# FFN weights kept as bf16 in DRAM: a hybrid decoder layer on eight cores

## What was changed

Two scratch tensors in DRAM, in bf16, take the weights. In the first sequence's second block (idx 22 to 43) SyncE writes each `wup` tile out once it has landed, and GpSimd's next fetch into that buffer waits for this store as well. At idx 44 SyncE writes the whole of `wdn` out in one DMA. From idx 52 of the first sequence, and from idx 5 of the second, SyncE fetches the `wup` tiles from the scratch, and in the second sequence also all of `wdn`; GpSimd no longer issues these. SyncE's program now follows `tail_order` too: its loads of `x` rows for the second sequence move from the first blocks of the FFN to the third and fourth (`ROWS_AT`), and its `y` stores stand at the steps of `STORE_AFTER`.

```diff
--- before.py
+++ after.py
@@ -199,6 +199,18 @@
     return at
 
 
+def up_kept(b, idx):
+
+    return idx >= 2 * NJ + 8 or b > 0 and idx >= NWU
+
+
+ROWS_AT = {2 * NJ + 3 + i: (0, i) for i in range(4)}
+ROWS_AT.update({2 * NJ + 10 + i: (1, i) for i in range(4)})
+ROWS_AT.update({2 * NJ + 17 + i: (2, i) for i in range(4)})
+ROWS_AT.update({3 * NJ + 12 + i: (3, i) for i in range(4)})
+STORE_AFTER = {("u", (tb + 1) * NJ + j): [4 * tb + i] for tb in range(3) for i, j in enumerate((3, 4, 5, 6))}
+STORE_AFTER.update({("d", 12 + i, 1): [11 + i] if i else [] for i in range(4)})
+STORE_AFTER[("d", 15, 1)] = [14, 15]
 LAST_HEAD = {2: [("wu", 0)], 14: [("ra", 0)], 22: [("ra", 1)], 34: [("ra", 2)], 36: [("t", 0)], 39: [("t", 1)]}
 for _j, _k in enumerate((10, 18, 30)):
     for _i in range(4):
@@ -563,6 +575,8 @@
     y_d = dram("y", [NSEQ, S, D], "ExternalOutput")
     scr_a = nc.dram_tensor("scr_acum", [3, 16, S], BF16).ap()
     scr_g = nc.dram_tensor("scr_gate", [2, NSEQ, 1024], F32).ap()
+    scr_u = nc.dram_tensor("scr_up", [NJ, 128, 8, 2, 128], BF16).ap()
+    scr_d = nc.dram_tensor("scr_down", [NJ, 128, 1024], BF16).ap()
     scr_w = nc.dram_tensor("scr_wout", [16, 128, 1024], BF16).ap()
 
     cnt = [0]
@@ -758,6 +772,7 @@
     d_wout, d_gbc = slots("d_wout", 2), slots("d_gbc", 2)
     a_ssq, a_eps, a_rstd, a_scaled, x1_set = (sig(n) for n in ("a_ssq", "a_eps", "a_rstd", "a_scaled", "x1_set"))
     d_wup, d_wdn = slots("d_wup", NWU), slots("d_wdn", 2)
+    d_su, d_sd, d_wuk, d_wdk = slots("d_su", NWU), slots("d_sd", 1), slots("d_wuk", NWU), slots("d_wdk", 2)
     f_tail, f_acc, f_mac, f_silu, f_act, f_corr, f_cp, f_add = (sig(n) for n in (
         "f_tail", "f_acc", "f_mac", "f_silu", "f_act", "f_corr", "f_cp", "f_add"))
 
@@ -1030,7 +1045,7 @@
                 t.then_inc(*u.filled)
             elif kind == "u":
                 idx = c
-                e.wait_ge(*d_wup[idx % NWU].at(b, idx))
+                e.wait_ge(*(d_wuk if up_kept(b, idx) else d_wup)[idx % NWU].at(b, idx))
                 q4 = idx // NJ
                 e.wait_ge(*PS.of("nt", b, 1, q4, 6).out)
                 e.wait_ge(*PS.of("nt", b, 1, q4, 7).out)
@@ -1039,8 +1054,8 @@
             elif kind == "d":
                 tt, nch = s[1:]
                 tb, i4 = tt // 4, tt % 4
-                e.wait_ge(*d_wdn[0].at(b, 20))
-                e.wait_ge(*d_wdn[1].at(b, 18))
+                e.wait_ge(*(d_wdk if b else d_wdn)[0].at(b, 20))
+                e.wait_ge(*(d_wdk if b else d_wdn)[1].at(b, 18))
                 u = PS.take("N", "dn", b, tt, nch)
                 e.wait_ge(*u.empty)
                 for j in range(NJ):
@@ -1738,8 +1753,12 @@
 
     def wup_issue(e, b, idx):
         if idx < 4 * NJ:
+            if up_kept(b, idx):
+                return
             if idx >= NWU:
                 e.wait_ge(*PS.of("up", b, idx - NWU, 1).full)
+                if NJ <= idx - NWU < 2 * NJ:
+                    e.wait_ge(*d_su[idx % NWU].at(idx - NWU))
             e.dma(wup[idx % NWU][:], wup_d[idx % NJ]).then_inc(*d_wup[idx % NWU].tick(b, idx))
 
     def pool_ra(e, b, j):
@@ -1790,6 +1809,8 @@
                     wup_issue(e, b, c + NWU - 1)
             elif kind == "wd":
                 k = s[2]
+                if b:
+                    continue
                 e.wait_ge(*x1_set.at(b, 15, 1))
                 e.wait_ge(*PS.of("out", b, 15, 1).full)
                 if c:
@@ -1874,38 +1895,61 @@
         e.dma(gate_bc[:], scr_g[0, b:b + 1, :].partition_broadcast(128)).then_inc(*d_gbc[0].tick(b))
 
     def sp_tail(e, b):
-        for tt in range(16):
+        def x_load(tt):
             e.wait_ge(*PS.of("yt", b, tt, 0).full)
             e.wait_ge(*PS.of("yt", b, tt, 1).full)
             if tt >= 4:
                 e.wait_ge(*x1_set.at(b, tt - 4, 1))
             e.dma(x1[tt][:], x_d[b, tt * 128:(tt + 1) * 128, :]).then_inc(*d_x1[tt % 4].tick(b, tt))
-        e.wait_ge(*PS.of("out", b, 15, 1).full)
-        e.dma(gate2_bc[:], scr_g[1, b:b + 1, :].partition_broadcast(128)).then_inc(*d_gbc[1].tick(b))
-
-        def rows(q4):
-            for i in range(4):
-                tt = 4 * q4 + i
-                if q4 < 2:
-                    e.wait_ge(*d_y[tt].at(b))
-                else:
-                    e.wait_ge(*PS.of("nt", b + 1, 0, q4 - 2, 7).full)
-                if q4:
-                    e.wait_ge(*xnormed.at(b + 1, 0, q4 - 1, i))
-                e.dma(x1[tt % 8][:], x_d[b + 1, tt * 128:(tt + 1) * 128, :]).then_inc(*d_xt[i].tick(b + 1, tt))
-
-        for tb in range(4):
-            if b + 1 < nseq and tb == 3:
-                rows(3)
-            for tt in range(4 * tb, 4 * tb + 4):
+
+        x_load(0)
+        x_load(1)
+        for s in tail_order(b, b == nseq - 1):
+            kind, c = s[0], s[1]
+            if kind == "t":
+                x_load(c)
+            elif kind == "wd" and b:
+                k = s[2]
+                e.wait_ge(*x1_set.at(b, 15, 1))
+                e.wait_ge(*PS.of("out", b, 15, 1).full)
+                if c:
+                    e.wait_ge(*PS.of("nt", b, 1, 3, 7).full)
+                e.dma(wdn[:, k:k + 2, :], scr_d[k:k + 2].rearrange("j p c -> p j c")).then_inc(*d_wdk[c].tick(b, k))
+            elif kind == "u":
+                if c == 0:
+                    e.wait_ge(*PS.of("out", b, 15, 1).full)
+                    e.dma(gate2_bc[:], scr_g[1, b:b + 1, :].partition_broadcast(128)).then_inc(*d_gbc[1].tick(b))
+                if b == 0 and NJ <= c < 2 * NJ:
+                    e.wait_ge(*d_wup[c % NWU].at(b, c))
+                    e.dma(scr_u[c - NJ], wup[c % NWU][:]).then_inc(*d_su[c % NWU].tick(c))
+                if b == 0 and c == 2 * NJ:
+                    e.wait_ge(*d_wdn[0].at(b, 20))
+                    e.wait_ge(*d_wdn[1].at(b, 18))
+                    e.dma(scr_d.rearrange("j p c -> p j c"), wdn[:]).then_inc(*d_sd[0].tick())
+                n = c + NWU - 1
+                if n < 4 * NJ and up_kept(b, n):
+                    if b == 0 and n == 2 * NJ + 8:
+                        for k in range(2 * NJ - NWU, 2 * NJ):
+                            e.wait_ge(*d_su[k % NWU].at(k))
+                    e.wait_ge(*PS.of("up", b, n - NWU, 1).full)
+                    e.dma(wup[n % NWU][:], scr_u[n % NJ]).then_inc(*d_wuk[n % NWU].tick(b, n))
+                if c in ROWS_AT and b + 1 < nseq:
+                    q4 = ROWS_AT[c][0]
+                    tt = 4 * q4 + ROWS_AT[c][1]
+                    if q4 < 2:
+                        e.wait_ge(*d_y[tt].at(b))
+                    else:
+                        e.wait_ge(*PS.of("nt", b + 1, 0, q4 - 2, 7).full)
+                    if q4:
+                        e.wait_ge(*xnormed.at(b + 1, 0, q4 - 1, tt % 4))
+                    e.dma(x1[tt % 8][:], x_d[b + 1, tt * 128:(tt + 1) * 128, :]).then_inc(*d_xt[tt % 4].tick(b + 1, tt))
+            for tt in STORE_AFTER.get(s, []):
                 e.wait_ge(*f_add.at(b, tt, 1))
                 e.dma(y_d[b, tt * 128:(tt + 1) * 128, :], x1[tt][:]).then_inc(*d_y[tt].tick(b))
-            if b + 1 < nseq and tb < 2:
-                rows(tb)
-            if b + 1 < nseq and tb == 1:
-                rows(2)
         for tt in range(16):
             e.wait_ge(*d_y[tt].at(b))
+        if b == 0:
+            e.wait_ge(*d_sd[0].at())
 
 
     def meet(e, count):
```

## What the kernel has to compute

```python
D_MODEL, BATCH, SEQ, D_FF = 1024, 16, 2048, 2816

def conv_ffn(h, w_up, conv_w, conv_b, w_down):
    u = causal_dwconv(h @ w_up, conv_w, conv_b)      # width 3, over positions
    g, val = jnp.split(u, 2, axis=-1)
    return (jax.nn.silu(g) * val) @ w_down

def reference(x, c, ...):
    mod = jax.nn.silu(c) @ w_ada + b_ada
    shift1, scale1, gate1, shift2, scale2, gate2 = ...
    h = rms_norm(x, norm1_g) * (1 + scale1) + shift1
    x = x + gate1 * hybrid_token_mixer(h, ...)       # block-sparse attention and an SSD group
    h = rms_norm(x, norm2_g) * (1 + scale2) + shift2
    return x + gate2 * conv_ffn(h, w_up, conv_ffn_w, conv_ffn_b, w_down)
```

## Baseline

| | |
|---|---|
| time, median of 3 runs | 3038.77 us (3036.43 to 3041.22) |
| profiled execution: its time, its span | 3045.09 us, 3043.6 us |
| spans of the 8 cores | 3012.3 to 3043.6 us |
| TensorE (PE) busy | 2542.0 us, 84% of the span |
| DMA queue of GpSimd (q0): bytes, share of 16 DMA engines | 158.42 MB, 31.6% |
| DMA queue of SyncE (q1): bytes, share | 74.42 MB, 7.5% |
| PE idle before up matmuls, ended by a `wup` DMA, whole span | 40.7 us in 22 waits |
| `wup` fetch, issue to landing, median | 7.0 us |
| `y` store and `x` load on SyncE, issue to landing | 2.6 us and 4.1 us |

### Its profile

The page is one execution under the profiler, slowest core; times in us unless marked ns, Lnnn a source line. Parts: engine busy times, 40 slices in busy tenths (PEclk is TensorE's granted clock), DMA queues, the critical chain, the costliest instruction groups (busy, mean ns, idle before and its releaser), DMA issues.

```text
span 3043.6 us, 49606 instructions; the slowest of 8 cores (3012.3 to 3043.6 us)
## 1 busy us (share of the span) xinstructions
PE 2542.0 (84%) x14824; PEld 1293.4 (42%) x14824; DVE 1507.6 (50%) x2774; ACT 1538.5 (51%) x2950; POOL 1106.7 (36%) x1608
## 2 busy tenths in 40 slices
PE   1157777599998998999997777769999899799999
PEld 0133333245555553444453333324555555344444
DVE  0037777334443346465473777723444334546654
ACT  0346555248888344245362645534888734434522
POOL 1154444401111555345454444430111255434443
PEclk9578888799999999999998888889999999999999
DMA  9752221410001339586654322131000223956753
GB/s 175 215 112 46 39 36 26 70 36 15 15 9 37 90 68 168 120 144 136 128 118 87 48 36 35 25 69 36 15 16 9 63 70 74 176 106 123 134 107 72
DMA packets 78748, 236.00 MB, mean 78 GB/s; under 512 B 9654, under 2 KB 13878, under 8 KB 77466
## 3 DMA queue, kind: packets, MB, share of 16 engines
q0 software_dynamic: 53056, 158.42, 31.6%
q1 hardware_dynamic: 25436, 74.42, 7.5%
HBM read 369.83 MB, written 21.38 MB: 129 GB/s over the span
## 4 chain that ended last, share of the span: by engine, by line
PE 62%; DVE 10%; DMA 9%; issue 8%; ACT 7%; POOL 2%; another core or an unknown queue 1%; DVEq 0%; POOLq 0%; ACTq 0%; SPq 0%
PE ps L114 54%; PE ps L117 4%; DMA wup<-w_up 4%; PE ps L121 4%; DMA wof<-w_out 3%; ACT agv L124 2%; DMA wv<-w_v 1%; DVE acc L139 1%; DVE yv L127 1%; DVE agv L139 1%; POOL actT L127 1%; DVE acc L127 1%; ACT acc L124 1%; DVE xdt L127 1%
## 5 line engine op out<-in xcount | busy, mean ns | idle before, releaser
L114 PE MATMUL ps<-hT,wup 128*128 128x512 bf16 x2816 | 626.8, 382 | 40.8 <-DMA wup<-w_up 40.7
L139 DVE SCALAR_TENSOR_TENSOR agv<-ps,pfm_sb,agv 128x511 f32<-128x511 f32 x704 | 482.2, 743 | 87.7 <-ACT agv L124 72.8
L114 PEld LDWEIGHTS ps<-hT,wup 128*128 128x128 bf16 x2816 | 275.4, 98 | 379.3 <-issue 61.0
L124 ACT ACTIVATE agv<-ps,pfm_sb 128x512 f32<-128x512 f32 x352 | 268.0, 780 | 236.0 <-POOL actT L127 137.6
L124 ACT ACTIVATE PT<-ps 128x512 bf16<-128x512 f32 (+3 forms) x640 | 317.7, 531 | 70.4 <-PE ps L114 58.6
L127 POOL TENSOR_TENSOR actT<-agv 128x512 bf16<-128x512 f32 x176 | 223.3, 1269 | 308.3 <-ACT agv L124 295.7
L158 POOL TENSOR_SCALAR_AFFINE_SELECT PT<-PT 128x128 bf16<-128x128 bf16 x256 | 73.4, 296 | 684.4 <-ACT PT L124 681.3
L114 PE MATMUL ps<-wdn,actT 128*128 128x512 bf16 x1408 | 309.3, 379 | 1.5 <-POOL actT L127 1.5
L114 PE MATMUL ps<-hT,wqk 128*128 128x512 bf16 x1024 | 264.4, 382 | 40.4 <-DMA wqk<-w_qk 40.4
L127 POOL TENSOR_TENSOR x<-x,tb 128x512 f32<-128x512 f32 x128 | 162.3, 1268 | 320.3 <-DVE tb L127 320.3
L114 PE MATMUL ps<-hT,wx 128*128 128x512 bf16 x768 | 238.4, 466 | 33.3 <-DVE acc L139 19.7
(11 more groups left out here) (182 smaller groups left out, 3979.3 us busy)
## 6 DMA issues: line engine op xcount, KB each, us to landing
wup<-w_up POOLq DMA_DIRECT2D x176, 512.0 KB, 7.0
wx<-w_xbc POOLq DMA_DIRECT2D x96, 256.0 KB, 3.9
x<-x SPq DMA_DIRECT2D x48, 512.0 KB, 4.1
y<-x SPq DMA_DIRECT2D x32, 512.0 KB, 2.6
wa<-w_ada POOLq DMA_DIRECT2D x6, 2048.0 KB, 24.8
wdn<-w_down POOLq DMA_DIRECT2D x22, 512.0 KB, 13.3
wof<-w_out SPq DMA_DIRECT2D x16, 512.0 KB, 4.7
xt<-x SPq DMA_DIRECT2D x16, 512.0 KB, 3.8
```

Source lines behind the costliest of these rows:

```text
L114: return NO_INST if self.h is None else self.h.matmul(out, lhsT=lhsT, rhs=rhs, start=start, stop=stop)
L124: return NO_INST if self.h is None else self.h.activation(out=out, in_=in_, func=func, **kw)
L139: return NO_INST if self.h is None else self.h.scalar_tensor_tensor(out=out, in0=in0, scalar=scalar, in1=in1, op0=op0, op1=op1)
```

## A guess before measuring

The FFN was taken as bound by TensorE nearly everywhere, its idle time mostly waits for up tiles. The terms -17.7 - 1.5 - 4.0 + 5 + 1 gave -17.2 us, so 3021.5 us, range 3013 to 3031.

## Measured

Faster: a run takes 0.56% less time than it did.

Timed in the same rounds, the changed kernel took 0.9944 of the time of the kernel before, 95% interval 0.9923 to 0.9964. On 3038.77 us that is 17 us less (11 to 23). The median of its five executions is 3025.62 us (lowest 3017.32); two of the five, and one of the five of the kernel before, ran with one die at a lower clock, so the ratio, which leaves those out, says more than the medians.

What follows compares the result with a forecast made beforehand.

Steps and rivals of the forecast that it cites:

- The way and the size of the whole: Whole kernel: 17.2 us less, 3021.5 us; faster by over 0.2% 0.88, within 0.2% 0.08, slower 0.04.
- the second sequence's FFN no longer waits for up tiles: Second sequence's first block: about 53 us of DMA instead of 106, within 76 us of matmuls; 17.7 us of waits go.
- 1.5 us of low clock: Second sequence's first block, PE clock 0.97: some 1.5 us of low clock go with the waits.
- The price of a bf16 fetch: DMA engines: an up tile in bf16 takes 1.6 us of all engines, against 3.2 us when cast.
- Fourth block of the first sequence: First sequence's fourth block: gains its 4.0 us of waits for up tiles.
- Stores in the second block of the first sequence: After the down projection, 3.2 + 1.6 us of DMA per tile against 3.4 of matmuls; 5 us lost.
- four buffers of lead: First sequence's second block: the lead covers some 14 us of a 15 us deficit over eleven tiles.
- The store of w_down beside the third block: First sequence's third block: 18 us of DMA beside the down projection's 38 us of slack; costs 1 us.
- The way to the other side: Stores not hidden at all: +31 us against -23, kernel takes 3047 us; chance of slower 0.04.

## Review

### Why the prediction was right, and where its steps missed

- **The way and the size of the whole.** The forecast was 17.2 us less, 3021.5 us; measured were 17 us less (11 to 23 by the interval). That they agree so closely is luck: two misses of about 9 and 8 us, the stores and an SSD stage, cancel, and so in part do two smaller ones (blocks 3 and 4 of the first sequence). The table by parts is of one execution each, on the mean of the cores, where the kernel got 19.1 us shorter.
- **Main cause: the second sequence's FFN no longer waits for up tiles, since a tile fetched in bf16 takes less of the DMA engines.** The forecast took 17.7 us of waits and 1.5 us of low clock out of it, 19.2 us. Measured: the first block went from 98.5 to 82.7 us and the second from 118.9 to 114.1, 20.6 us together, with the waits at 0.0 and the granted clock at 1.00 in the stretch that had 0.97. The terms inside are less exact than their sum: the 17.7 us are the slowest core's, the mean of the cores waited 15.9, and the 6.7 us that they spent at half clock are worth up to 3.4 us, not 1.5. With this part alone taken back the two blocks were at 99.4 and 118.6 us again and the kernel at 1.0019 of its old time. The price of a bf16 fetch, forecast at 1.6 us of all engines, measured 1.6. That it is the DMA time and not SyncE's issuing was shown by letting GpSimd issue the same bf16 fetches: 83.0 and 113.9 us, and 0.9945 of the old kernel's time.
- **Fourth block of the first sequence.** The forecast took its 4.0 us of waits, as the slowest core had them. They did go, but the mean of the cores had 1.5 us of them, and the block got 2.0 us shorter: the term was right in kind and read from one core that was not typical.
- **Stores in the second block of the first sequence, forecast +5 us: the term that was mis-sized, it measured +14.1** (120.2 to 134.3 us, waits 5.5 to 16.9). The forecast set 3.2 + 1.6 us of DMA against 3.4 of matmuls for eleven tiles, and let four buffers of lead cover 14 us of the deficit. The row that gave this block 1.9 us of waits began ten us into it; from its start that core waited 6.1. While both queues work, a casting fetch takes 3.6 us of all engines (6.03 MB in 68.5% of 60 us) and a store 1.4 us (6.32 MB in 28.8%), 5.0 us per tile, and in those 60 us the engines were 97.3% taken. That is a deficit of some 17 us in eleven tiles, of which at most 3 seem to have been covered. The lead of four tiles is 14 us of matmuls, and a fetch alone now needs 11.9 us to land instead of 8.4 in the same stretch; that this is why the lead was worth so little is argued from these numbers, as no run changed the number of buffers. It is the traffic and not the wait for the store: with the same stores from another buffer, which no fetch had to wait for, the block still took 133.2 us and PE waited 16.9.
- **The store of w_down beside the third block, forecast +1 us.** The block did not get longer; it got 3.9 us shorter (124.4 to 120.5), the 46.5 us that the store takes to land notwithstanding. That the down projection's slack hides it was right. Most of the 3.9 us come from a term that the forecast left out, GpSimd's time: PE's waits for the next block's rows, which GpSimd and VectorE prepare, fell from 2.9 to 0.8 us and its time at half clock from 1.7 to 0.0. With GpSimd issuing the bf16 fetches the waits were 2.9 us and the block took 126.4 us; SyncE's new order alone gave 0.5 us.
- **What the sum did not have: the second SSD stage, 8.1 us shorter (378.6 to 370.5).** The prediction looked at the FFN alone. In the kernel before, five small VectorE additions in each SSD stage take 3.7 us instead of 0.15, as each starts 0.19 us after GpSimd has begun a row of operations without a gap. In the changed kernel GpSimd's program is shorter; just ahead of the second of these places it stands still for 0.20 us, with an instruction packet on the queues at that moment, and the addition goes first. With 32 idle memsets put into GpSimd's program the second addition took 3.7 us again and the stage took 376.3 us, 5.8 of the 8.1 back. The missing one saves more than its 3.6 us, for TensorE's time at half clock in the stage fell from 124.7 to 111.1 us as well, worth up to 6.8 us. That the place of the instructions in GpSimd's program is the reason rests on this run, on the packet seen at the gap, and on a third kernel, with GpSimd issuing the bf16 fetches, whose one fast addition stands at a nearly equal place modulo a packet of 128 instructions (remainders 66 and 63). That the slow additions hang on small shifts between the two engines was shown outright: in the kernel before, with four small memsets put ahead of GpSimd's row, none of the ten was left and the kernel took 0.9849 of its time. The start of the addition against GpSimd's issue is not the whole rule: in that third kernel it was the same 0.18 to 0.19 us and the addition still fast.
- **The way to the other side** that the forecast named, stores not hidden at all, was nearer the truth for the up tiles than the likely case (35 us less 8 of moved row loads and 14 of lead, 13 us, against 14.1 measured), but the 18 us of the w_down store did not come.

### What to carry to other kernels

Price a transfer in time of all DMA engines, and price it with the other queue at work: where a tile's DMA time comes out above the matmuls' own, don't count on buffers to cover the deficit: here the fetches that should have filled them got slower too. Weights that are used again and cast each time were cheaper here from a bf16 copy (20.6 us in the second sequence), and writing the copy beside casting fetches cost 14.1 us of it; to write it where the DMA engines are idle follows from this but was not tried. When a stage that a change doesn't touch gets faster or slower, compare single instructions of the same place in both traces before calling it noise: one small instruction at 25 times its length pointed at more time (46 us) than the whole change gave (17 us).

### What the runs showed of the hardware

- A VectorE addition of 128x3 with both inputs in SBUF took 3.7 us when it began 0.18 to 0.19 us after GpSimd's issue of a DMA that is followed, with no gap over 0.03 us, by three GpSimd operations on SBUF, and 0.15 us when it began 0.07 us ahead of the issue, or 0.06 us after it. One place, on eight cores, took 0.15 us at 0.18 to 0.19 us too. The wait lasted to the end of the row, not of one operation, and the addition had started 0.44 us ahead of the row's first. Without these waits the two SSD stages were 23 and 25 us shorter.
- A 0.20 us gap in GpSimd's stream, with an 8 KB instruction packet within 0.1 us of it, at the same point on every core, went with one of these turned around; 32 memsets earlier in GpSimd's program undid it. The length of an engine's program can so change the time of a stage that comes long after.
- Casting 0.52 MB (bf16 side) took 3.2 us of all 16 DMA engines, alone in the second sequence's first block (14.49 MB in 104.9% of 84 us) and beside row loads and `y` stores, and 3.6 us beside the bf16 stores. From bf16 to bf16 a fetch took 1.6 us (15.17 MB in 55.1% of 84 us) and a store 1.4.
- A chain of waits that alternates between store and fetch (11 + 12 us a turn) was not what set the time: without that dependence the block kept its length, 133.2 against 134.3 us.
